# Raising weight tiles one further ahead at the entry of a middle block, and moving modulation sums, in a three-engine weight pipeline

### What does this kernel compute?

```python
proj = x @ w_in
qkv = jax.nn.silu(causal_depthwise_conv(proj[..., :o1], conv_w))   # 4 taps, 2048 channels
z = proj[..., o1:o2]
b_logit, a_logit = proj[..., o2:o3], proj[..., o3:]
q = l2_normalize(q) * GDN_HEAD_K ** -0.5; k = l2_normalize(k)
beta = jax.nn.sigmoid(b_logit)
g = -jnp.exp(a_log) * jax.nn.softplus(a_logit + dt_bias)
o = gated_delta_rule_chunked(q, k, v, g, beta)
...
```

### What does the change do?

ScalarE raises two tiles of `qkv` before it waits for the taps, instead of one, and raises one tile in each of the first seven turns of its loop and none in the last. VectorE lowers a tile after each of the two scalings of `x`; the reading of the decay inputs becomes `decays_in`, behind the taps of the first tile, where a tile was lowered before. In the layers, the sum of modulation part 8 goes into the attention loop, part 10 is taken from its bank three turns earlier, and the first of the next layer's sums goes one turn later in the `down` product.

```diff
--- before.py
+++ after.py
@@ -1146,7 +1146,6 @@
                 next(bg)
                 hand_back()
                 narrow_turned(("bf", 0), 4)
-                ada_column(8)
                 pe.wait_ge(consts_in, 32)
                 pe.wait_ge(*qkT_ready.nth(at, 4))
                 u = 0
@@ -1165,9 +1164,9 @@
                         if u < 7:
                             scores_a(u + 1)
                         next(bg)
-                        if u == 4:
+                        if u in (1, 4):
                             hand_back()
-                            ada_column(9)
+                            ada_column(9 if u == 4 else 8)
                         attend_T("A", h_, t, u, 1)
                         if u:
                             ph, pt = divmod(u - 1, NT)
@@ -1242,7 +1241,7 @@
                         ada_row(11)
 
                 def between_down(c):
-                    if l + 1 < DEPTH and c in (0, 3, 6, 8):
+                    if l + 1 < DEPTH and c in (1, 3, 6, 8):
                         next_column((c + 1) // 3)
 
                 up(FF1 // P, 16, between_up)
@@ -2007,7 +2006,7 @@
             state["var"], state["centre"], state["split"] = 0, 0, iter(SPLIT["middle"][2:])
             high_shifted_rows("gxT", 48, 56, late)
             keep_narrow(("ba", 0), 16)
-            high(1)
+            high(2)
             act.wait_ge(*rows.full(a.at, ("gconv", 0)))
             conv = R[:, rows.slot(a.at, ("gconv", 0)), :]
             halves = [slice(4 * q, 4 * q + 4) for q in range(2)]
@@ -2044,7 +2043,8 @@
                 if n == 6:
                     act.wait_ge(*g_gate.nth(a.at, 4))
                     do(norms, norms, ACT.Sqrt).then_inc(*g_gated.event(a.at))
-                high(1)
+                if n < 7:
+                    high(1)
                 if n:
                     silu(n - 1)
                 if n == 1:
@@ -2708,7 +2708,6 @@
                 dve.wait_ge(*psum.vacated(v.at, ("bf", 0)))
                 dve.nop().then_inc(*rows.frees(v.at, ("bf", 0)))
                 low(1)
-                ada_in(8)
 
                 def background():
                     def one(kind, c, dst):
@@ -2806,8 +2805,8 @@
                     stt(scores[:, b, 0, 0:K], scores[:, b, 0, 0:K], rsum[:, b, 0:1],
                                       scores[:, b, 1, 0:K], ALU.mult, ALU.add).then_inc(*probs.event(v.at))
                     dve.wait_ge(*probs.last(v.at))
-                    if u == 4:
-                        ada_in(9)
+                    if u in (2, 4):
+                        ada_in(9 if u == 4 else 8)
                     if u % 2 == 0:
                         next(bg)
                     if u:
@@ -3012,7 +3011,7 @@
                         return
                     for _ in range(2 if j > 13 and j % 2 else 1):
                         next(steps_, None)
-                    if j == 17:
+                    if j == 14:
                         ada_in(10)
                     if j == 20:
                         ada_in(11)
@@ -3027,7 +3026,7 @@
                         V.tensor_copy(modc[:, 0:16], R[:, rows.slot(v.at, ("nextc", 0)), 0:16]
                                       ).then_inc(*rows.frees(v.at, ("nextc", 0)))
                         dve.wait_ge(*rows.vacated(v.at, ("nextc", 0)))
-                    if l + 1 < DEPTH and c in (1, 5, 8):
+                    if l + 1 < DEPTH and c in (2, 5, 8):
                         next_in(c // 3)
                 if l + 1 < DEPTH:
                     next_in(3)
@@ -3046,25 +3045,27 @@
             shifted_rows("gxT", modc[:, 48:56], modc[:, 56:64], lambda q: low(q))
             for n in range(2):
                 scale_x(Pass(LAYERS[-1]), "ln2", n)
+                low(1)
             dve.wait_ge(*rows.full(v.at, ("lnc", 0)))
             V.tensor_copy(modc[:, 0:48], R[:, rows.slot(v.at, ("lnc", 0)), 0:48]
                           ).then_inc(*rows.frees(v.at, ("lnc", 0)))
             dve.wait_ge(*rows.vacated(v.at, ("lnc", 0)))
-            dve.wait_ge(*rows.full(v.at, ("gpar", 0)))
             par = R[:, rows.slot(v.at, ("gpar", 0)), :]
             d16 = decays.rearrange("p (t h) -> p t h", t=NT)
             b16 = beta.rearrange("p (t h) -> p t h", t=NT)
             t16 = tmp[:, 0:16]
-            V.tensor_copy(cums[:, 0:8], par[:, 0:8])
-            low(1)
-            dve.wait_ge(*psum.full(v.at, ("ba", 0)))
-            pairs_ = banks[psum.slot(v.at, ("ba", 0))][:, 0:32].rearrange("p (t h) -> p t h", t=NT)
-            V.tensor_copy(b16, pairs_[:, :, 0:8])
-            tt(d16, pairs_[:, :, 8:16], par[:, 8:16].unsqueeze(1).to_broadcast([P, NT, GV]), ALU.add
-               ).then_inc(*psum.frees(v.at, ("ba", 0)))
-            V.tensor_copy(nw, par[:, 16:144]).then_inc(*rows.frees(v.at, ("gpar", 0)))
-            dve.wait_ge(*psum.vacated(v.at, ("ba", 0)))
-            stt(t16, decays, -1.0, decays, ALU.mult, ALU.min).then_inc(*g_gate.event(v.at))
+
+            def decays_in():
+                dve.wait_ge(*rows.full(v.at, ("gpar", 0)))
+                V.tensor_copy(cums[:, 0:8], par[:, 0:8])
+                dve.wait_ge(*psum.full(v.at, ("ba", 0)))
+                pairs_ = banks[psum.slot(v.at, ("ba", 0))][:, 0:32].rearrange("p (t h) -> p t h", t=NT)
+                V.tensor_copy(b16, pairs_[:, :, 0:8])
+                tt(d16, pairs_[:, :, 8:16], par[:, 8:16].unsqueeze(1).to_broadcast([P, NT, GV]), ALU.add
+                   ).then_inc(*psum.frees(v.at, ("ba", 0)))
+                V.tensor_copy(nw, par[:, 16:144]).then_inc(*rows.frees(v.at, ("gpar", 0)))
+                dve.wait_ge(*psum.vacated(v.at, ("ba", 0)))
+                stt(t16, decays, -1.0, decays, ALU.mult, ALU.min).then_inc(*g_gate.event(v.at))
 
             def spread8(col):
                 return col.unsqueeze(2).to_broadcast([P, GV, P])
@@ -3110,7 +3111,9 @@
                 i.then_inc(*g_conv.event(v.at))
                 dve.wait_ge(*g_conv.last(v.at))
                 dve.nop().then_inc(*psum.frees(v.at, ("qkv", p)))
-                if n not in (1, 2, 6):
+                if n == 0:
+                    decays_in()
+                if n not in (0, 1, 2, 6):
                     low(1)
                 if n == 1:
                     dve.wait_ge(*g_gated.nth(v.at, 1))
```

### Where does the old version spend its time?

The page is one execution under the profiler, slowest core; times in us unless marked ns, Lnnn a source line. Parts: engine busy times, 40 slices in busy tenths (PEclk is TensorE's granted clock), DMA queues, the critical chain, the costliest instruction groups (busy, mean ns, idle before and its releaser), DMA issues.

```text
span 2835.5 us, 36425 instructions
## 1 busy us (share of the span) xinstructions
PE 2619.1 (92%) x13906; PEld 2223.9 (78%) x13906; DVE 2163.9 (76%) x2718; ACT 1526.3 (54%) x1806; POOL 24.1 (1%) x46
## 2 busy tenths in 40 slices
PE   7889889898998889989989988899999999999997
PEld 6667769876777779868979976788888888888885
DVE  6777677778766777666766566798988989898896
ACT  2344444434344345436534345577777777777773
POOL 0000000000000000000000000000000000000000
PEclk8999999999999999999999999799999999999998
DMA  9744336576643455443125671599989999998994
GB/s 356 279 145 146 134 134 236 196 294 253 218 138 133 154 187 209 162 155 107 56 77 199 174 249 68 212 363 348 371 342 369 344 351 364 348 372 342 369 345 177
DMA packets 104753, 671.66 MB, mean 237 GB/s; under 512 B 11984, under 2 KB 12240, under 8 KB 27136
## 3 DMA queue, kind: packets, MB, share of 16 engines
q1 hardware_dynamic: 97584, 622.08, 59.1%
q0 software_dynamic: 6992, 47.19, 4.9%
HBM read 665.03 MB, written 4.19 MB: 236 GB/s over the span
## 4 chain that ended last, share of the span: by engine, by line
PE 66%; DVE 22%; ACT 5%; issue 4%; DMA 2%; PEld 0%; DVEq 0%; SPq 0%; ACTq 0%; PEldq 0%
PE bank L852 20%; PE bank L854 19%; PE bank L853 19%; DVE W_low L2275 8%; ACT W_high L1749 2%; PE bank L1287 2%; DVE work L2360 1%; DVE arena L2265 1%; PE bank L1629 1%; DMA W<-in_w_middle 1%; DMA W<-in_w_layer 1%; DVE work L2592 1%; DMA arena<-in_w_layer 1%; DVE acted L2575 1%; DVE work L2590 1%
## 5 line engine op out<-in xcount | busy, mean ns | idle before, releaser
L2275 DVE TENSOR_TENSOR W_low<-W,W_high 128x1024 fp32r<-128x1024 f32 x426 | 496.6, 1207 | 290.3 <-ACT W_high L1749 284.5
L1749 ACT ACTIVATE W_high<-W 128x1024 fp32r<-128x1024 f32 x426 | 421.8, 1039 | 406.8 <-PE bank L854 192.8
L853 PE MATMUL bank<-W_low,arena_parts 128*128 128x512 f32 (+1 forms) x1128 | 444.6, 394 | 0.0
L852 PE MATMUL bank<-W_high,arena_parts 128*128 128x512 f32 (+1 forms) x984 | 396.7, 403 | 23.9 <-DVE W_low L2275 13.6
L854 PE MATMUL bank<-W_high,arena_parts 128*128 128x512 f32 (+1 forms) x984 | 388.8, 395 | 0.0
L854 PE MATMUL bank<-hT_high,W_low 128*128 128x256 f32 (+2 forms) x1208 | 347.9, 288 | 0.0
L852 PE MATMUL bank<-hT_high,W_high 128*128 128x256 f32 (+1 forms) x1088 | 316.6, 291 | 26.8 <-DVE W_low L2275 18.7
L853 PE MATMUL bank<-hT_low,W_high 128*128 128x256 f32 (+1 forms) x1088 | 311.2, 286 | 0.0
L852 PE MATMUL bank<-W_high,hT_high 128*128 128x512 f32 (+1 forms) x640 | 263.1, 411 | 25.2 <-DVE W_low L2275 10.7
L852 PE MATMUL bank<-arena_parts 128*128 128x512 f32 x672 | 269.3, 401 | 1.5 <-issue 1.5
L853 PE MATMUL bank<-W_low,hT_high 128*128 128x512 f32 (+1 forms) x672 | 266.4, 397 | 0.0
(11 more groups left out here) (429 smaller groups left out, 4769.7 us busy)
## 6 DMA issues: line engine op xcount, KB each, us to landing
W<-in_w_layer SPq DMA_DIRECT2D x170, 1024.0 KB, 4.9
W<-in_w_expert SPq DMA_DIRECT2D x148, 1024.0 KB, 4.9
arena<-in_w_expert SPq DMA_DIRECT2D x114, 1024.0 KB, 4.9
W<-in_w_middle SPq DMA_DIRECT2D x58, 1024.0 KB, 4.9
arena<-in_w_layer POOLq DMA_DIRECT2D x40, 1024.0 KB, 7.6
consts<-in_w_expert SPq DMA_DIRECT2D x37, 1024.0 KB, 5.0
R<-in_w_expert SPq DMA_DIRECT2D x37, 1024.0 KB, 5.1
R<-in_rows_layer SPq DMA_DIRECT2D x70, 256.0 KB, 5.7
```

Source lines behind the costliest of these rows:

```text
L852: mm(bank, lhs[0], rhs[0], start=start, stop=False)
L853: mm(bank, lhs[0], rhs[1], start=False, stop=False)
L1749: do(high_slot(at, w)[:, cols], raw(at, w)[:, cols], ACT.Copy).then_inc(main_highs.filled[main_highs.slot(at, w)], 1)
L2275: tt(lows(at, w)[:, cols], raw(at, w)[:, cols], high_slot(at, w)[:, cols].bitcast(F32), ALU.subtract).then_inc(*low_ready.event(at))
```

### How long did it take before?

| | |
|---|---|
| median of 3 runs | 2841.63 us (2836.32 to 2843.75) |
| the profiled execution | 2837.39 us, span 2835.5 us |
| mean granted TensorE clock | 0.959 |
| TensorE busy | 2619.1 us (92%) |
| weight loads of TensorE | 2223.9 us (78%) |
| VectorE busy | 2163.9 us (76%) |
| ScalarE busy | 1526.3 us (54%) |
| DMA | 671.66 MB, mean 237 GB/s |

### What was predicted before the run?

The prediction saw TensorE fed by eight weight tiles, each loaded, raised by ScalarE and lowered by VectorE first. Stalls +25 us less 6 give +19 on 2841.6, less a little filled in later: 2858 us, range 2844 to 2870.

### Did it help?

Slower: a run takes 0.85% more time than it did.

| | before | after |
|---|---|---|
| median | 2842.69 us (2836.32 to 2845.27, 4 runs) | 2865.70 us (2863.34 to 2868.91, 4 runs) |
| ratio to before, 95% interval | | 1.0085 (1.0065 to 1.0105) |
| span of the profiled execution | 2835.5 us | 2862.5 us |

What follows compares the result with a forecast made beforehand.

Steps and rivals of the forecast that it cites:

- The direction and the cause: Entry's ScalarE loop: raises need the slot of TensorE's running product, so in-order ScalarE stalls; slower, chance 0.78.
- the gate functions, the logarithm and the tap copies: ScalarE's loop: silu, gates and next tap copy stand behind the raise's wait; second turn's gates finish 2.0 + 5.75 us after its start.
- +5 us by the start of the fourth weight tile: Entry, second turn: VectorE lowers the fourth tile only after the late gates, 5 us later than before.
- +8 by the decays and the fifth: Entry, third turn: its Ln on ScalarE adds 8 us in the same way.
- +12 in the turns behind: Entry, later turns: about 3 us behind per tile, square sums and norms waiting too, 12 us more.
- 6.6 us for a tile at full clock: Entry, TensorE: the time one weight tile was said to take at full clock.
- The third tile's later load: Entry: load queued behind a row reusing the last scaling's slot, which ends about 2.4 us later; lands near 1270.6, not 1268.30.
- the wait of 6.36 us for the second tile: Entry: TensorE's 6.36 us standstill goes, because VectorE lowers the second tile right after the first scaling.
- About nothing gained: Entry: TensorE starts the third tile near 1272.9 instead of 1274.4, out of a low clock, so about nothing is gained.
- 6 us of at most 7.9: Layers: moved modulation sums give back at most 4.5 + 3.4 us of TensorE's waits; 6 us counted.
- The other side: Raises ahead do not stall ScalarE; the 6.36 us and all 7.9 us of modulation waits go, about 2828 us; faster 0.09.

### Why was the prediction right?

**The direction and the cause held.** The kernel became slower because ScalarE's raises moved one tile further ahead than two slots for raised tiles allow. Each raise of the loop from the second on then waits until TensorE has finished the product that it is computing, and since ScalarE works in order, silu, the gate functions and the next tap copy wait with it. The trace shows six such waits, 54.0 us in all, and none before. The raises alone, in the kernel before, cost 38 us (2878.56 against 2840.14 us). With ScalarE's raises alone put back, the changed kernel took 2829.68 us, 0.9965 of the kernel before, where the changed kernel took 1.0085 of it. With the same order and unused memory as slots for three more raised tiles it took 2838.88 us, 0.9993 of the kernel before.

**What the stall costs is what stands behind it.** The prediction named the gate functions, the logarithm and the tap copies. With each raise moved behind its turn's silu and gates, the raises still waited 25.3 us for TensorE, but the kernel took only 2832.41 us: most of the loss was the work behind the stall, and the stall was also shorter. In the changed kernel the gates ended 5.75 us behind the second turn's raise, exactly the figure that the trace of the kernel before gave. Of that, three loads of activation tables are 3 x 1.28 us. The Trainium skill ("ScalarE: Activation LUTs", What ACT_TABLE_LOAD costs) gives about 1283 ns for a load and about 1380 ns more for a drain with each switch; the trace agrees on the load (1.28 us), but the first one began 0.02 us behind the raise and the next function 0.02 us behind the load, so no such drain is seen here.

**The terms of the sum.** The prediction had +5 us by the start of the fourth weight tile, +8 by the decays and the fifth, and +12 in the turns behind, 25 in all. Measured were 6.6, 7.1 (13.7 less 6.6) and 19.4, in all 33.2 us. The term that was too small is the last. There TensorE stood still 3.4 us for the squares, which come behind the fifth turn's raise (it waited 4.5 us), 5.8 us for the normed keys, whose root comes behind the sixth's (14.6 us), and 4.6 us for the copies of turned tiles, behind the seventh's (10.8 us). The sum also had no term for the low clock: over the entry the granted clock was 0.80 instead of 0.90, and the same 549 matmuls were busy 9.0 us longer. Behind TensorE's wait of 9.26 us for the fourth tile the granted clock was 0.50 (its lower level, 1.2 GHz) from 1286 to 1290 us and 1.00 (2.4 GHz) from 1291 us on, 0.71 on average over that tile's 8.0 us; before, the third tile's 48 matmuls took 5.9 us at 1.00. The Trainium skill ("TensorE: Matmul & The Clock Gate", Part 1) says that an idle array runs at 1.2 GHz; the trace agrees. The prediction's 6.6 us for a tile at full clock were read from a window that holds 52 matmuls, more than the 48 of a tile.

**The third tile's later load.** The prediction said that the wait of 6.36 us for the second tile goes, and comes back as a wait for the third, whose load stands in the queue behind a row that needs the last scaling's slot. It did: the queue took up that load 1.35 us behind the scaling's end, as before (1258.11 behind 1256.76; 1260.92 behind 1259.56), TensorE's wait was 6.19 us, and the tile could be raised 16.5 us behind the first scaling instead of 13.7. "About nothing gained" was right for the changed kernel, where the third tile started 18.9 us behind the first scaling (18.3 by the prediction), and where the whole entry was 119.24 us against 119.35 with VectorE's old order. It was wrong for VectorE's order as such: with ScalarE's raises put back the entry took 82.08 us against 86.09 before, 4.0 us less. The stalled raises had hidden that gain.

**The modulation sums.** The prediction counted 6 us of at most 7.9. TensorE's waits for these sums fell by 7.3 us (4.5 + 2.8). The first scaling was reached at 1249.50 us of the span instead of 1254.57. Over all six traces, the four with the moved sums reached it at 1245.3 to 1249.8 us, the two with the old order at 1254.6 and 1258.5; the means differ by 8.7 us. Traces of the same code differ by up to 4.5 us here, so the gain is known to a few microseconds. The moved sums had no run of their own; in this stretch the kernels differ in nothing else.

**The sum.** In the profiled executions -5.1 + 33.2 - 1.1 = +27.0 us; in the medians +23.0 us, where 16 were forecast. The time, 2865.7 us, lies in the range of 2844 to 2870 us, above the 2858 us called likeliest. The entry lost 8.2 us more than the sum had; the time stayed in the range because the range was wide, not because the sum was close. The other side, in which the raises stay ahead without stalling and all gains remain, was put at 2828 us. The run nearest to it, with the extra slots, in which one raise still stalls, measured 2838.88 us. That the changed kernel with the raises put back came to 2829.68 us does not bear it out: there nothing is raised further ahead.

### What carries over to other kernels?

Here, raising one tile further ahead needed more slots than there were. Before a producer is moved ahead, look up which consumer frees the slot that it will need, and whether that consumer has finished by then or is only running. If it must wait on an in-order engine, put that wait behind the work that others wait for, which here took back 29.3 of the entry's 33.2 us. A change in several parts can hold a gain that one part hides, so each part is worth a run of its own: the change without its raises is 10 us faster than the kernel before.

### What did the runs show that I had not expected?

The low clock multiplied the loss: TensorE's standing still grew by 24.1 us and the same matmuls took 9.0 us more. The stretch from the entry to the end varied from 1493.8 to 1502.6 us over the six traces, with no relation to the raises that these runs show. TensorE stood still there for 68.0 to 70.6 us in all six, so the spread is in how long its matmuls were busy (1423.2 to 1434.5 us), and its cause stays open. It is as large as the gain of the layers, which is why the marks inside the trace were needed beside the medians.
